# Modulation pairs laid two units apart between chunks, and the bank copy ahead of the low parts

## The diff under test

In a gap of three or four units that holds two pairs, `places` becomes [1, 3], so that two projection units lie between the pairs. This applies to the second gap of the first four head turns. One pair moves from the last gap of turn `DIL, 2` to the first gap of turn `MEM_OD, 0`. In `follow`, VectorE's copy of a chunk's bank comes ahead of the low parts and the rotary work of the same unit; it came behind them. The number of modulation units and all arithmetic stay.

```diff
@@ with_mod
     places = [-(-(j + 1) * n // (pairs + 1)) for j in range(pairs)]
-    if (n, pairs) == (3, 2):
-        places = [2, 3]
+    if pairs == 2 and n in (3, 4):
+        places = [1, 3]
@@ OD_TURNS
-                     + [(DIL, 0, (1, 3, 1, 1), (0, 1, 1, 1)), (DIL, 1, (1, 2, 1, 1), (0, 1, 1, 1)), (DIL, 2, (1, 2, 1, 1), (0, 1, 1, 1)),
-                        (MEM_OD, 0, (1, 1, 1, 1), (0, 1, 1, 1)), (MEM_OD, 1, (1, 2, 1, 0), (0, 0, 0, 0))],
+                     + [(DIL, 0, (1, 3, 1, 1), (0, 1, 1, 1)), (DIL, 1, (1, 2, 1, 1), (0, 1, 1, 1)), (DIL, 2, (1, 2, 1, 1), (0, 1, 1, 0)),
+                        (MEM_OD, 0, (1, 1, 1, 1), (1, 1, 1, 1)), (MEM_OD, 1, (1, 2, 1, 0), (0, 0, 0, 0))],
@@ VectorE, follow
                 for unit in units:
                     U = POS[unit]
+                    if U in ROWS_BY:
+                        mod_rows(ROWS_BY[U])
                     lo_to(split_behind(U - 1))
                     ropes_behind(*unit)
-                    if U in ROWS_BY:
-                        mod_rows(ROWS_BY[U])
                     if U in SUMS_BY:
                         mod_columns(SUMS_BY[U])
```

## The computation

```python
def reference(x, mem, ..., c_2, ctx_2, c_ctx_2, mod_w_2, mod_b_2, ...):
    x = first_block(x, mem, ...)            # even_layer, odd_layer, rms_norm
    return second_block(x, c_2, ctx_2, c_ctx_2, mod_w_2, mod_b_2, ...)

def second_block(x, c, ctx, c_ctx, mod_w, mod_b, norm_g, ...):
    sc, scc = jax.nn.silu(c), jax.nn.silu(c_ctx)
    for i in range(DEPTH):                   # DEPTH = 2
        shift, scale, gate = jnp.split(sc @ mod_w[i] + mod_b[i], 3, axis=-1)
        cshift, cscale, cgate = jnp.split(scc @ mod_w[i] + mod_b[i], 3, axis=-1)
        h_lat = rms_norm_2(x, norm_g[i]) * (1.0 + scale[:, None]) + shift[:, None]
        h_ctx = rms_norm_2(ctx, norm_g[i]) * (1.0 + cscale) + cshift
        ...                                  # RG-LRU or differential attention
        x = x + gate[:, None] * y_lat
```

## Where the time went without the edit

| what | value |
|---|---|
| time, median of 3 runs | 2539.21 us (2538.58 to 2545.73) |
| the profiled execution | 2533.66 us, span 2531.9 us |
| mean granted TensorE clock | 0.998 |
| TensorE busy (PE) | 2480.7 us, 98% |
| VectorE busy (DVE) | 1475.4 us, 58% |
| ScalarE busy (ACT) | 1179.2 us, 47% |
| DMA queue q1, share of 16 engines' span | 52.6% |

### One profiled run, no edit

One profiled execution on the slowest core, in us unless ns is written; L12 is line 12 of the kernel. 1 busy time (PEld: TensorE's weight loads), 2 busy tenths in 40 slices (PEclk: granted clock), 3 DMA queues, 4 the chain that ended last, 5 costly groups with the idle time before them and its releaser, 6 DMA issues.

```text
span 2531.9 us, 31507 instructions
## 1 busy us (share of the span) xinstructions
PE 2480.7 (98%) x12008; PEld 1947.6 (77%) x12008; DVE 1475.4 (58%) x1951; ACT 1179.2 (47%) x1741; POOL 265.9 (11%) x140
## 2 busy tenths in 40 slices
PE   6999999999999999999999999999999999999998
PEld 5887777777777677688877777788887787877877
DVE  4644444554545554466676767734746576665775
ACT  6544344553444444456655565623625334253462
POOL 0000000000000000002455555200300000000000
PEclk9999999999999999999999999999999999999999
DMA  6568777735787777776233333323435444344434
GB/s 229 182 186 267 240 235 259 250 116 191 246 257 258 241 249 252 240 243 188 79 96 94 93 95 91 117 90 126 150 100 153 131 125 139 118 148 130 129 101 149
DMA packets 277315, 429.43 MB, mean 170 GB/s; under 512 B 14518, under 2 KB 93132, under 8 KB 276044
## 3 DMA queue, kind: packets, MB, share of 16 engines
q1 hardware_dynamic: 275788, 422.28, 52.6%
q10 hardware_dynamic: 1408, 5.51, 0.6%
HBM read 425.64 MB, written 2.10 MB: 169 GB/s over the span
## 4 chain that ended last, share of the span: by engine, by line
PE 93%; DVE 2%; ACT 2%; DMA 1%; issue 1%; SPq 0%; ACTq 0%; DVEq 0%
PE ps L768 65%; PE ps L1149 13%; PE ps L841 3%; PE ps L1132 2%; PE ps L1260 1%; PE ps L919 1%; PE ps L1278 1%; PE ps L946 1%; PE ps L819 1%; PE ps L1104 1%; PE ps L852 1%; ACT ring_hi L1405 1%; PE ps L931 1%; DMA ring<-in_att_w_in 0%; PE ps L1269 0%
## 5 line engine op out<-in xcount | busy, mean ns | idle before, releaser
L1405 ACT CAST ring_hi<-ring 128x1024 fp32r<-128x1024 f32 (+2 forms) x598 | 619.5, 1039 | 997.8 <-PE ps L768 564.1
L1912 DVE TENSOR_TENSOR ring_lo<-ring,ring_hi 128x1024 fp32r<-128x1024 f32 (+2 forms) x520 | 627.2, 1212 | 671.4 <-ACT ring_hi L1405 668.6
L768 PE MATMUL ps<-ring_hi,act_hi 128*128 128x512 f32 (+2 forms) x1272 | 511.8, 402 | 10.8 <-issue 4.4
L768 PE MATMUL ps<-ring_hi,act_lo 128*128 128x512 f32 (+2 forms) x1272 | 491.9, 387 | 0.0
L768 PE MATMUL ps<-ring_lo,act_hi 128*128 128x512 f32 (+2 forms) x1272 | 490.8, 386 | 0.0
L768 PE MATMUL ps<-ring_hi,features_hi 128*128 128x512 f32 x1152 | 457.7, 397 | 3.2 <-DVE features_lo L2665 2.2
L768 PE MATMUL ps<-ring_hi,features_lo 128*128 128x512 f32 x1152 | 449.3, 390 | 0.0
L768 PE MATMUL ps<-ring_lo,features_hi 128*128 128x512 f32 x1152 | 448.6, 389 | 0.0
L768 PEld LDWEIGHTS ps<-ring_hi,act_hi 128*128 128x128 f32 x1272 | 239.4, 188 | 113.5 <-issue 47.1
L768 PEld LDWEIGHTS ps<-ring_hi,act_lo 128*128 128x128 f32 x1272 | 239.5, 188 | 50.5
L768 PEld LDWEIGHTS ps<-ring_lo,act_hi 128*128 128x128 f32 x1272 | 240.1, 189 | 42.3
(11 more groups left out here) (273 smaller groups left out, 2454.0 us busy)
## 6 DMA issues: line engine op xcount, KB each, us to landing
ring<-in_mod_w SPq DMA_DIRECT2D x192, 512.0 KB, 4.9
ring<-in_att_w_in SPq DMA_DIRECT2D x128, 512.0 KB, 3.8
ring<-in_ev_w_in SPq DMA_DIRECT2D x104, 512.0 KB, 4.7
ring<-in_od_w_in SPq DMA_DIRECT2D x96, 512.0 KB, 4.6
ring<-in_lru_w_in SPq DMA_DIRECT2D x64, 512.0 KB, 4.1
ring<-in_ev_w_out SPq DMA_DIRECT2D x40, 512.0 KB, 4.2
ring<-in_lru_w_out SPq DMA_DIRECT2D x40, 512.0 KB, 3.7
ring<-in_od_w_out SPq DMA_DIRECT2D x36, 512.0 KB, 4.5
```

Source lines behind the costliest of these rows:

```text
L768: mm = pe.matmul(PS[:, bank, 0:n], a, w[:, k - k0, :], start=(k == k_first and j == 0), stop=(k == k_last and j == 2))
L1405: act.copy(high(U, n), raw(U, n)).then_inc(s_hi, 1)
L1912: dve.tensor_tensor(out=low(U, n), in0=raw(U, n), in1=high(U, n).bitcast(F32), op=ALU.subtract).then_inc(s_lo, 1)
```

## Forecast, written ahead of the run

TensorE, busy 98% of the span, was taken to bound the kernel. Waits of 5.2 us plus 1.5 us of faster products made 6.7 us at most; less 1.5 to 2 us, about 5 us gained: 2534.5 us, range 2529 to 2541.

## Timing with the edit

Change in run time: -0.39%.

| | before | after |
|---|---|---|
| time, median of 6 runs each | 2539.16 us (2537.07 to 2545.73) | 2529.39 us (2528.87 to 2531.23) |
| ratio of the times | | 0.9961, 95% interval 0.9951 to 0.9972 |
| the profiled execution | 2533.66 us, span 2531.9 us | 2529.74 us, span 2527.9 us |

A forecast was written before the change was run, and what follows sets the result against it.

The forecast's parts named there:

- TensorE's short waits for the copy: 190 to 1100 us: TensorE idles only for short waits; those for VectorE's bank copy are 2.0 us and 3.2 us in three.
- all four: The waits for the copy, one at 338 and three more, longest at 1060, all expected gone: 2.0 + 3.2 = 5.2 us.
- the two long ones: Waits at 338 (2.0 us) and 1060 (2.2 us), where a single unit between two chunks puts copy and sum together.
- the low parts ahead of the copy: At 338 VectorE first makes two low parts (2.48 us), which waited for a transfer and ScalarE's cast, then copies.
- the products behind the first wait: Behind 338, the next unit's 12 products took 4.44 us against 2.95 us earlier; 1.5 us may come back.
- later weights and held low parts: Around 338 an earlier TensorE meets later weights, and the early copy holds a low part back: 1.5 to 2 us off.
- the deduction: The 1.5 to 2 us taken off the gain for later weights and a held low part, leaving about 5 us.
- The 2534.5 us: Forecast time of the whole kernel after the change, from about 5 us gained.
- the sum's upper end: Four waits of 5.2 us plus 1.5 us of faster products behind the first wait: 6.7 us at most.
- The range: Forecast span for the whole kernel's time: 2529 to 2541 us.
- The other side: Moved pair delays projection weights, held low parts stall products: four stalls of 2 to 4 us, about 2548 us; slower: 0.07.

## Looking back

### Why the prediction was right in direction and too small in size

**The main cause.** The kernel is bound by TensorE, which stood still for VectorE's copy of a finished modulation chunk at four places between 190 and 1104 us (counted from the start of the execution, as all places below), and ran at half clock (1.2 GHz) behind the two longest of these waits, behind the second in some executions only. The change removes the waits and with them the slow stretches. Between the first projection chunk and the odd layer's output product the kernel took 999.3 and 1000.7 us in two profiles before, and 991.64 and 991.65 us in two profiles after. That is 7.6 to 9.1 us, of the 9.8 us measured (interval 7.1 to 12.4 us).

| place | gained (us) | of which |
|---|---|---|
| 338 | 4.5 | wait for the copy 2.0, slow products behind it 1.6, wait for an eviction by ScalarE 0.8, the rest 0.1 |
| 957 and 1029 | 1.4 | small waits for the copy, 0.4 and 0.95 |
| 1060 | 1.6, or 3.1 with a slow stretch | wait for the copy 2.5, slow sum and products 1.6 in the second profile of before; less 0.9 for a new wait on ScalarE |

(The rows are differences between start times of the same instructions in the profiles before and after; 0.1 us is spread elsewhere.)

**Which part did it.** Both, and each does most of its work at another place. With only the pairs laid further apart the kernel took 5.5 us less, with only the copy ahead of the low parts 6.2 us less. By start times in the traces, the order alone gained about 2.7 us at 338, 1.4 us at 957 and 1029 and 0.6 us at 1060; the placement alone gained 1.3 us at 338 and 1.6 us at 1060, and with it the slow products that follow the wait there in some executions. (From the first projection chunk to the odd layer's output product they took 996.2 us with the placement and 996.0 us with the order, but the second number has slow products at 1060 in it and the first has none.) With the order and the odd turn's pair changed and the even turns' places left, the kernel took 2531.7 us, beside 2529.8 us for the whole change. The order matters at 338: with the places of the even turns changed but the copy left behind the low parts, the kernel took 2537.5 against 2538.9 us, which can't be told from no change. In its trace VectorE stood 3.44 us in front of a low part whose cast by ScalarE was late behind an eviction, and the copy stood behind it. The Trainium skill (TensorE: Matmul & The Clock Gate, the section Architectural detail) says that VectorE works through its queue strictly in order; the trace agrees, with a copy that could start at 332.6 and started at 336.28. The placement matters at 1060: with the order alone, VectorE came to the copy from 1.4 us of head work and the wait only fell from 2.2 to 1.6 us; with the pair moved, 12 products lie between and it is gone.

**The steps of the prediction.**

- That TensorE's short waits for the copy bound this part, and that all four would go: right. That the two long ones come from a single unit between two chunks: right at 1060, and at 338 only in part, as the larger distance alone left 1.4 us of 2.0 us there; the low parts ahead of the copy, which the prediction named too, held it. The four waits were put at 5.2 us in the wait list; as starts of instructions they were 2.0 + 2.5 + 1.4 = 5.9 us.
- That the products behind the first wait would be faster by about 1.5 us: right, 4.51 us before and 2.96 us after from start to next start.
- That later weights and held low parts would take 1.5 to 2 us back: wrong. After the change no product in that region waits for a low part or for weights. ScalarE's waits for transfers were idle time of an engine that was not the last to arrive. What did come back is 0.9 us at another place: ScalarE's eviction of a projection chunk is no longer covered by the pair of modulation units that was moved (a wait of 0.78 us at 1057.9).
- Two terms were missing. The pair in the even turn now lies between the two units of which the second waited 0.65 us for ScalarE's eviction, so 0.8 us more went at 338. And the wait at 1060 costs a slow stretch too in some executions: the one profile at hand had full clock there, the second profile of the same kernel 12 products in 4.38 us where they need 2.96.
- With the deduction gone and these terms in, the sum is 7.6 us against the first profile and 9.1 us against the second, where 5 us had been predicted. The 2534.5 us started from the right median, but the sum was read from a profiled execution that was 5.5 us faster than it, with one slow stretch fewer between 190 and 1104 us than a second profile of the same kernel. The gain of 0.39% had been given a chance of 0.22, as the sum's upper end, 6.7 us, is 0.26%; the missing terms take it past that. The range held narrowly: 2529.4 us is 0.4 us above its lower end.
- The other side, new stalls by weights that arrive later (2548 us): none appeared, and neither part alone made the kernel slower.

**What the first pair of profiles hid.** Its spans differ by 4.0 us only: after began its first run of products 2.8 us later, and took 0.9 us more behind the odd layer's output product. In that last part after has a slow stretch that before has not, behind a wait for VectorE of 2.2 us that both have (before, then after; 234 products, and the granted clock of 4 us of after in it):

```profile
2472.86 53.35 PE ps L768 x234
...
2467.31 54.98 PE ps L768 x234
...
2468.00:2472.00 4.00, 4.00 (x13) 3.08 (x12) 0.00 (x0) 0.08 (x1) 0.00 (x0) 0.57 0.00 0
```

That is 1.6 us against after, at a place where the change does nothing; elsewhere in that part after was 0.7 us shorter. The start took from 104.9 to 109.4 us in eight profiles of six kernels that share it, without order: it was 105.0 and 109.0 us in two profiles of the kernel before, and 107.8 and 104.9 us in two of the kernel after. What in the start differs was followed only to the clock: over 30 us that begin at 30 to 34 us it was 1.00 in the three profiles with a start of 105 us, 0.96 and 0.91 in those with 107.0 and 107.8 us, and 0.89 or 0.90 in the three with one of 109 us.

### What to carry to other kernels

A short wait of the bounding engine can cost more than its own length, so count the products behind it as well, and take a second profile of the kernel before where they are counted: one execution shows a slow stretch and the next does not. Where the bounding engine waits for a small copy by another engine, ask both how late the copy may be (its distance from the consumer) and what stands ahead of it in that engine's program; here either alone left a wait of 0.8 to 1.6 us. Judge such a change by the time between two landmarks around it, not by the span of one pair of profiles, and see first that the slow stretches between the landmarks are the same in both.

### What the runs showed of the hardware

Waits of less than 2.5 us were followed by half clock. In the windows of 4 us behind the wait at 342 in the second profile of before, the granted clock was 0.57 and then 1.00:

```profile
344.00:348.00 4.00, 4.00 (x14) 2.53 (x16) 1.23 (x1) 0.20 (x1) 0.00 (x0) 0.57 0.35 134
348.00:352.00 4.00, 4.00 (x25) 2.83 (x18) 0.00 (x0) 0.82 (x1) 0.00 (x0) 1.00 0.77 238
```

It followed each listed wait of 1.4 and 1.9 to 2.0 us at 338 (four profiles), none after waits of 0.8 us there (two profiles), and the wait at 1060 in three of four profiles, 1.6 us long in one of them. The 2.0 us wait for ScalarE near 838, that the change does not touch, was followed by it in seven of eight, and the 2.2 us wait for VectorE near 2467, that it does not touch either, in five of eight. The same wait, in the same program, gave it in one execution and not in another. The Trainium skill (TensorE: Matmul & The Clock Gate, the section Part 1: The HAM clock gate) says that the array runs at 1.2 or 2.4 GHz, by how busy it has been; the trace agrees, with products 0.43 us apart in the slow stretch and 0.23 us apart behind it.

Each slow stretch at these places cost 1.4 to 1.6 us of TensorE's time. The times of the kernel before spread from 2533.5 to 2545.7 us. Most of those executions have no trace, but for nearly all the mean granted clock is on record, and the time goes with it: the four at 0.998 took 2533.5 to 2534.0 us, the seven at 0.994 took 2541.1 to 2543.3 us and the one at 0.993 took 2545.0 us. Four executions of the kernel after at 0.998 took 2527.3 to 2529.2 us, so it is faster at the same clock too. Where in those executions the clock was low stays open.
